# Heavy and light experts interleaved chunk by chunk, with each finished expert's output added into xa through PSUM

## The chip, the cores and the metric

The kernel runs on one core of one Trainium2 chip. The metric is the device time of one execution in microseconds (us). A core has five engines with an instruction queue each: TensorE (PE in the profile, its weight loads are PEld), VectorE (DVE), ScalarE (ACT), GpSimd (POOL) and SyncE (SP), which here only issues transfers. Each engine works through its own queue in order and waits on semaphores for the others.

## What is computed

Two residual layers over 256 tokens of width 1024. Each has a mixer (attention and a recurrent branch), then a channel mixer: dense in layer 0, eight experts with the top two chosen per token in layer 1. The change is in the expert part:

```python
logits = (xf @ router_w).astype(jnp.float32)
top_vals, top_idx = lax.top_k(logits, TOP_K)
top_w = jax.nn.softmax(top_vals, axis=-1)
comb = jnp.sum(jax.nn.one_hot(top_idx, N_EXPERTS, dtype=jnp.float32) * top_w[..., None], axis=1)
out = jnp.zeros((b * s, d), jnp.float32)
for e in range(N_EXPERTS):
    ye = (jax.nn.silu(xf @ w_gate[e]) * (xf @ w_up[e])) @ w_down[e]
    out = out + comb[:, e:e + 1] * ye
# then: layer_norm(DEEPNORM_ALPHA * x + out)
```

w_gate and w_up are 1024 x 3584 for each expert, w_down is 3584 x 1024, all in float32.

## The kernel before

**Weights.** All weights come in units of 128 x 2048 f32 (1 MB). SyncE fetches unit k into one of eight slots of `stage` once unit k-8 is used. Every unit is then split in two: ScalarE rounds it to `head` (`split`, L552 to L556, four slots, so it waits until TensorE has used unit k-4), and VectorE writes the remainder over the stage slot as `rest` (L923 to L927). TensorE multiplies with both parts and so keeps nearly float32 accuracy.

**Chunks.** An expert is 14 chunks of 256 hidden columns, and a chunk is three units: two for gate and up (one per half of the model width) and one for down. A heavy expert (up to 128 tokens) takes three matmuls per block, head x head, rest x head and head x rest (`three`, L1516): 24 for gate and up and 12 for down. A light expert (up to 64 tokens, positions 1, 3, 5, 7) puts the token heads and the token rests side by side in one 128-wide block and needs two matmuls per block (`gate_up_light`, `down_light`): 16 and 8. It pays for this with a copy of the lower half out of PSUM by ScalarE (`lower_half`, L615) and one matmul that adds it to the upper half (`fold`, L1760).

**Order.** Positions 0 to 7 run one after the other: 14 chunks of a heavy expert, 14 of a light one, and so on, 112 chunks. Which expert stands at a position is worked out from the token counts at run time (`RANKING`, spread over the first eight chunks). In chunk c the engines do this, and the order is written by hand:

- TensorE (L1960 to L2007): wait for hid(c), turn hid(c), gate and up of chunk c+1, then any extra work, wait for hT(c), down of chunk c (with the fold of c+1 between its two halves if c+1 is light).
- ScalarE (L818 to L844): extra work, head of the down unit of c, hT head of c, heads of the two gate/up units of c+2, silu of c+1.
- VectorE (L1430 to L1454): the same units' rests in the same order, then `hid` of c+1 (silu x up). `hid` of a heavy chunk is L968, of a light one L981.

**Extra work.** The tokens of an expert are picked out of all tokens by matmuls with a 0/1 matrix `sel` (`gather`: eight pieces per set of experts, one per chunk; ScalarE takes a piece to `xg_sum` and `xg_head`, L786 and L796, VectorE makes `xg_rest`). `sel` is turned (`turn_sel`) and used to weigh the output. A finished expert's output stands in PSUM banks 4 and 5; ScalarE and VectorE take it out as `ye_head` and `ye_rest` (L772, L1388), and in the next expert's first chunk `scatter` (L1893) adds it with eight matmuls into four PSUM blocks (banks 2, 3, 6, 7), which stay occupied through all experts. In the last expert four matmuls with the identity (L1989) add `xa`, the scaled residual, to the same blocks. The last norm reads the sum from PSUM.

Of the kernel before, what the change touches and what calls it, by code (L numbers as in the profile page):

```python
# [19 lines left out]
F32 = mybir.dt.float32  # L20
# [39 lines left out]
SETS = ((0,), (1, 2), (3, 4), (5, 6), (7,))  # L60
SET_OF = {e: (s, a) for s, members in enumerate(SETS) for a, e in enumerate(members)}
SELT_AT = 1
PIECES_AT = (5, EXPERT_CHUNKS + 1, EXPERT_CHUNKS + 1, EXPERT_CHUNKS + 1, 0)
# [4 lines left out]
RESIDUAL_AT = 5  # L68
GATHER_AT = ((2, 0), (3, 0), (6, 0), (7, 0), (4, 0), (5, 0), (2, 256), (3, 256))
FLAG_AT = 20  # L70
MOE_CHUNKS = EXPERTS * EXPERT_CHUNKS

# [29 lines left out]
def build(nc, t, out):  # L102
    with ExitStack() as ctx:
# [179 lines left out]
        count_taken, order_ready, tile_gated = sem("count_taken"), sem("order_ready"), sem("tile_gated")  # L283
        ident_rounded, lower_taken, folded = sem("ident_rounded"), sem("lower_taken"), sem("folded")
# [8 lines left out]

        PIECES = len(SETS) * KD

# [12 lines left out]

        def gathered(again, s, k):
# [5 lines left out]
            return ps[:, 1, 2 * CAP:2 * CAP + n]  # L315
# [37 lines left out]
        def expert_unit(u):  # L353
# [4 lines left out]
            if c == MOE_CHUNKS - 1 or i == 2:  # L358
                e, j = divmod(c, EXPERT_CHUNKS)
                return e, min(3 * j + 4, EXPERT_UNITS - 1)  # L360
            e, j = divmod(c + 1, EXPERT_CHUNKS)
# [6 lines left out]
        def expert_done(again, e):  # L368

            k0 = UNIT_MOE + again * EXPERTS * EXPERT_UNITS  # L370
            return k0 + EXPERT_UNITS * (e + 1) + (2 if e < EXPERTS - 1 else 0)
# [5 lines left out]
        def light(again, c):  # L377

            return not again and c // EXPERT_CHUNKS in LIGHT

        LIGHT_CHUNKS = [c for c in range(MOE_CHUNKS) if c // EXPERT_CHUNKS in LIGHT]
# [4 lines left out]

        def weights_at(s):

            return SELT_AT + len(SETS[s])

        def set_and_chunk(c):

            s, a = SET_OF[c // EXPERT_CHUNKS]
            return s, c - SETS[s][0] * EXPERT_CHUNKS
# [154 lines left out]
        def _(act):  # L549
# [213 lines left out]
            def ye_heads(again, e):  # L763

                act.wait_ge(slot_w_ready, again * len(SETS) + SET_OF[e][0] + 1)
                act.wait_ge(xa_ready, 3)
                for h in range(2):
# [4 lines left out]
                    act.activation(ye_head[:, h * 512:(h + 1) * 512], ps[:, 4 + h, :], ACT.Copy,  # L772
# [9 lines left out]
            def xg_gain(again, s, k):  # L782

                n = len(SETS[s]) * CAP
                act.wait_ge(xg_ps, piece_of(again, s, k) + 1)
                act.activation(xg_sum[:, k, 0:n], gathered(again, s, k), ACT.Identity, scale=vec(1, "ln1_g", k),  # L786
                               bias=vec(1, "ln1_b", k)).then_inc(xg_gained_act, 1)

            def xg_heads(again, s, k):

                n = len(SETS[s]) * CAP
# [4 lines left out]
                act.activation(xg_head[:, s % 2, k, 0:n], xg_sum[:, k, 0:n], ACT.Copy).then_inc(xg_h, 1)  # L796

            def experts(again):
# [19 lines left out]
                for c in range(MOE_CHUNKS):  # L818
                    s, j = set_and_chunk(c)
                    if SELT_AT < j <= weights_at(s):  # L820
                        e = SETS[s][j - SELT_AT - 1]
                        act.wait_ge(selT_ps, again * EXPERTS + e + 1)
                        act.activation(selT[:, e % 2, :], ps[:, 1, 2 * CAP:4 * CAP], ACT.Copy
                                       ).then_inc(selT_ready, 1)
# [1284 lines left out]
```

## Time and profile before

| what | us |
|---|---|
| median of 3 runs | 1366.07 (1363.22 to 1370.33) |
| the profiled execution, its own time | 1368.55 |
| its span | 1366.7 |
| TensorE matmul busy | 1280.3 (94%) |
| TensorE weight load busy | 982.0 (72%) |
| VectorE busy | 1136.4 (83%) |
| ScalarE busy | 989.4 (72%) |
| DMA, mean over the span | 309 GB/s |

The span is the time between the first and the last instruction on the chip. A matmul row lasts some 0.39 us while the next one starts 0.23 us later, as matmuls are pipelined, so the busy share of TensorE says little, and start-to-start distances are what to read. The same holds to a smaller degree for ScalarE and VectorE, whose rows overlap by some 0.1 us. The expert part runs from 403 to 1352 us. In what follows h(c) is the start of `hid` of chunk c on VectorE, of which there is one for each of the 112 chunks.

### The profile page before, as it was taken

The numbers are of one execution on the slowest core, as the hardware profiler recorded it, in microseconds if no ns is written. First come the engines' busy times: TensorE is split into PE (matmuls) and PEld (weight loads), VectorE is DVE, ScalarE is ACT, GpSimd is POOL, SyncE is SP. The second block draws the span as 40 slices with busy tenths as digits, with TensorE's granted clock in tenths as the row PEclk, the third lists the DMA queues.
The fourth block names the chain that finished last, engine by engine and source line by source line (L and its number), as shares of the span: only waits on it lengthen the run. The fifth ranks groups of instructions, "written<-read, shape, count | busy, mean of one in ns | idle before, by whom it ended". The sixth has DMA issues, their size and how long they took to land.

```text
span 1366.7 us, 16145 instructions
## 1 busy us (share of the span) xinstructions
PE 1280.3 (94%) x6018; PEld 982.0 (72%) x6018; DVE 1136.4 (83%) x1052; ACT 989.4 (72%) x1020; POOL 66.7 (5%) x49
## 2 busy tenths in 40 slices
PE   9999999989988999988999988899998889999995
PEld 7977888879867887555888755588875558886553
DVE  6786754469779998899888998988898998889997
ACT  5756333366756778788787888878788887778884
POOL 2001500005001010000000000000000000000000
PEclk9999999999999999999999999999999999999999
DMA  9643655545328899999999999999999999999992
GB/s 355 258 141 137 223 185 187 187 152 183 126 91 306 322 358 370 368 400 411 358 355 360 378 393 359 416 352 358 363 375 382 380 413 352 357 365 374 405 402 86
DMA packets 59763, 421.76 MB, mean 309 GB/s; under 512 B 6896, under 2 KB 7056, under 8 KB 9504
## 3 DMA queue, kind: packets, MB, share of 16 engines
q1 hardware_dynamic: 57440, 413.16, 78.8%
q0 software_dynamic: 1856, 7.37, 1.6%
q8 instruction: 50, 0.82, 0.2%
q14 instruction: 33, 0.27, 0.1%
q10 hardware_dynamic: 384, 0.13, 0.0%
HBM read 418.02 MB, written 2.62 MB: 308 GB/s over the span
## 4 chain that ended last, share of the span: by engine, by line
PE 66%; DVE 22%; ACT 7%; DMA 2%; issue 2%; ACTq 0%; SPq 0%; DVEq 0%
DVE rest L926 17%; PE ps L1518 16%; PE ps L1520 16%; PE ps L1519 16%; ACT head L555 5%; PE ps L1754 4%; PE ps L1756 4%; DMA xa<-x 2%; PE ps L1779 1%; PE ps L1889 1%; PE ps L1809 1%; PE ps L1811 1%; PE ps L1763 1%; PE ps L1611 1%; DVE hid L981 1%
## 5 line engine op out<-in xcount | busy, mean ns | idle before, releaser
L926 DVE TENSOR_TENSOR rest<-stage,head 128x2048 fp32r<-128x2048 f32 x391 | 905.5, 2331 | 117.7 <-ACT head L555 116.5
L555 ACT ACTIVATE head<-stage 128x2048 fp32r<-128x2048 f32 x391 | 742.9, 1910 | 57.8 <-PE ps L1520 37.5
L1754 PE MATMUL ps<-head,xg_head 128*128 128x512 f32 x448 | 187.4, 418 | 0.0
L1756 PE MATMUL ps<-rest,xg_head 128*64 128x512 f32 x448 | 181.8, 406 | 0.0
L1518 PE MATMUL ps<-head,xg_head 128*128 128x512 f32 x448 | 181.0, 404 | 0.0
L1520 PE MATMUL ps<-head,xg_rest 128*128 128x512 f32 x448 | 175.9, 393 | 0.0
L1519 PE MATMUL ps<-rest,xg_head 128*128 128x512 f32 x448 | 175.7, 392 | 0.0
L1518 PE MATMUL ps<-head,hT_head 128*128 128x512 f32 x312 | 122.9, 394 | 0.0
L1519 PE MATMUL ps<-rest,hT_head 128*128 128x512 f32 x312 | 121.7, 390 | 0.0
L1520 PE MATMUL ps<-head,hT_rest 128*128 128x512 f32 x312 | 121.6, 390 | 0.0
L1754 PEld LDWEIGHTS ps<-head,xg_head 128*128 128x128 f32 x448 | 87.6, 195 | 43.8 <-issue 4.9
L622 ACT ACTIVATE hT_head<-ps 128x256 fp32r<-128x256 f32 (+1 forms) x67 | 28.2, 420 | 100.0 <-PE ps L1779 97.0
L1520 PEld LDWEIGHTS ps<-head,xg_rest 128*128 128x128 f32 x448 | 84.7, 189 | 18.4
L1518 PE MATMUL ps<-head,xT_head 128*128 128x512 f32 x240 | 95.8, 399 | 1.6 <-DVE xT_rest L1107 1.0
L1519 PEld LDWEIGHTS ps<-rest,xg_head 128*128 128x128 f32 x448 | 85.2, 190 | 16.2
L1809 PE MATMUL ps<-head,hT_head 128*128 128x512 f32 x224 | 96.0, 429 | 0.7 <-DVE hT_head L1355 0.7
L1518 PEld LDWEIGHTS ps<-head,xg_head 128*128 128x128 f32 x448 | 85.0, 190 | 16.2
L1520 PE MATMUL ps<-head,xT_rest 128*128 128x512 f32 x240 | 94.3, 393 | 0.0
L1519 PE MATMUL ps<-rest,xT_head 128*128 128x512 f32 x240 | 94.2, 392 | 0.0
L1811 PE MATMUL ps<-rest,hT_head 128*64 128x512 f32 x224 | 88.5, 395 | 0.0
L599 ACT ACTIVATE act_sb<-ps 128x256 f32<-128x256 f32 (+1 forms) x66 | 27.5, 417 | 72.0 <-PE ps L1520 72.0
L1756 PEld LDWEIGHTS ps<-rest,xg_head 128*64 128x64 f32 x448 | 62.4, 139 | 18.3
(261 smaller groups left out, 1627.8 us busy)
## 6 DMA issues: line engine op xcount, KB each, us to landing
stage<-units SPq DMA_DIRECT2D x391, 1024.0 KB, 6.7
ln_rows<-ln_g POOLq DMA_DIRECT2D x4, 512.0 KB, 5.3
ln_rows<-ln_b POOLq DMA_DIRECT2D x4, 512.0 KB, 7.4
rel_bias_by_distance<-rb_rows POOLq DMA_DIRECT2D x1, 1536.0 KB, 11.1
xT_in<-x_channels SPq DMA_DIRECT2D x2, 512.0 KB, 6.8
xa<-x SPq DMA_DIRECT2D x1, 1024.0 KB, 22.3
bias<-rel_bias_by_distance POOLq DMA_DIRECT2D x1, 1024.0 KB, 12.3
out<-xa SPq DMA_DIRECT2D x4, 256.0 KB, 2.0
```

The lines of the kernel that those rows point to most:

```text
L555: act.activation(head[:, k % HEAD_SLOTS, :], stage[:, k % STAGE_SLOTS, :], ACT.Copy).then_inc(head_ready, 1)
L599: act.activation(act_sb[:, 0:banks, :], ps[:, 0:banks, 0:FC], ACT.Silu).then_inc(act_ready, 1)
L622: act.activation(turned_head(g)[:, :, 0:banks * P], ps[:, bank, :].rearrange("p (k s) -> p k s", k=2)[:, :, 0:banks * P], ACT.Copy).then_i ...
L926: dve.tensor_tensor(rest[:, k % STAGE_SLOTS, :], stage[:, k % STAGE_SLOTS, :], head[:, k % HEAD_SLOTS, :].bitcast(F32), ALU.subtract).then ...
L981: dve.tensor_tensor(hid[0:HALF_CAP, 0, :], act_sb[0:HALF_CAP, 0, :], ps[0:HALF_CAP, 0, FC:2 * FC], ALU.mult).then_inc(hid_ready, 1)
L1518: pe.matmul(dst, lhs_head, rhs_head, start=start, stop=False, skip_group_check=True)
L1519: pe.matmul(dst, lhs_head, rhs_rest, start=False, stop=False, skip_group_check=True)
L1520: return pe.matmul(dst, lhs_rest, rhs_head, start=False, stop=stop, skip_group_check=True)
L1754: pe.matmul(ps[:, 0, :], xg_head[:, s % 2, n, a * CAP:(a + 1) * CAP], wh, start=(n == 0), stop=False, skip_group_check=True)
L1756: last = pe.matmul(ps[0:HALF_CAP, 0, :], xg_head[:, s % 2, n, a * CAP:a * CAP + HALF_CAP], wr, start=False, stop=False, skip_group_check=True)
L1809: pe.matmul(ps[:, 4 + h, :], turned_light(g)[:, f, :], wh, start=(start and f == 0), stop=False, skip_group_check=True)
L1811: last = pe.matmul(ps[0:HALF_CAP, 4 + h, :], turned_light(g)[:, f, 0:HALF_CAP], wr, start=False, stop=(stop and f == 1), skip_group_check= ...
```

## The change

The 112 chunks are put in another order, by the list `ORDER`: first eight chunks of heavy expert 0, then one light and one heavy chunk in turn (48 pairs), then the last eight chunks of light expert 7. Two experts are thus open at a time. The down blocks of even positions stand in banks 2 and 3, those of odd positions in banks 4 and 5, and banks 6 and 7 are for pieces and for adding outputs. There is no room left for four blocks that stay, so a finished expert is added to `xa` at once: in four consecutive chunks one block each, `xa` through the identity, then the two matmuls with `selT`, and in the chunk after ScalarE copies the block back to `xa`. For the last two experts the blocks are kept in PSUM and the last norm reads them as before. Positions 0 and 1 get a set of their own; of the other sets two pieces are gathered per chunk, for four chunks, where it was one piece for eight. ScalarE's and VectorE's extra work now stands behind their hT step instead of ahead of the down unit's split. The ranking is done two to three chunks earlier.

```diff
+LEAD = 8
+HEAVY_LINE = [(2 * n, j) for n in range(PAIRS) for j in range(EXPERT_CHUNKS)]
+LIGHT_LINE = [(2 * n + 1, j) for n in range(PAIRS) for j in range(EXPERT_CHUNKS)]
+ORDER = HEAVY_LINE[:LEAD]
+for _light, _heavy in zip(LIGHT_LINE, HEAVY_LINE[LEAD:]):
+    ORDER += [_light, _heavy]
+ORDER += LIGHT_LINE[-LEAD:]
+SCATTER = {END[_e] + 2 + _b: (_e, _b) for _e in range(EXPERTS - 2) for _b in range(BLOCKS)}
+CLOSE = {END[EXPERTS - 2] + 2 + _n: divmod(_n, 2) for _n in range(BLOCKS)}
...
+            def take_tokens(again, e, b):
+                i, h = divmod(b, 2)
+                act.wait_ge(scattered, again * ADDS + BLOCKS * e + b + 1)
+                act.activation(xa[:, i, h * 512:(h + 1) * 512], ps[:, 6 + b % 2, :], ACT.Copy).then_inc(added, 1)
...
-                    if PIECES_AT[s] < j <= PIECES_AT[s] + KD and s < len(SETS) - 1:
-                        xg_gain(again, s + 1, j - PIECES_AT[s] - 1)
-                        xg_heads(again, s + 1, j - PIECES_AT[s] - 1)
                     if c < MOE_CHUNKS - 1:
                         split(k0 + 3 * c + 4)
-                    if c and c % EXPERT_CHUNKS == 0:
-                        ye_heads(again, c // EXPERT_CHUNKS - 1)
                     if light(again, c):
                         hT_light_heads(g0 + c)
                     else:
                         hT_heads(g0 + c, 1, 1)
+                    if c - 1 in TURN_SEL:
+                        take_selT(again, TURN_SEL[c - 1])
+                    for s, k in GATHER.get(c - 1, ()):
+                        xg_gain(again, s, k)
+                        xg_heads(again, s, k)
+                    if c - 1 in SCATTER:
+                        take_tokens(again, *SCATTER[c - 1])
+                    if c - 1 in END:
+                        ye_heads(again, END.index(c - 1))
...
+            def scatter(again, e, b):
...
+                dst = ps[:, 6 + b % 2, :]
+                pe.matmul(dst, ident[:, :], xa[:, i, cols], start=True, stop=False)
+                pe.matmul(dst, selT[:, e % 2, tok], ye_head[:, cols], start=False, stop=False)
+                pe.matmul(dst, selT[:, e % 2, tok], ye_rest[:, cols], start=False, stop=True).then_inc(scattered, 1)
```

`END[e]` is the place of expert e's last chunk in `ORDER`: 19, 34, 47, 62, 75, 90, 103, 111. `BLOCKS` is 4, `PAIRS` 4, `EXPERT_CHUNKS` 14. `xg_rests`, `ye_rests` and `slot_weights` on VectorE move in the same way as their partners on ScalarE.

What TensorE does with a finished expert. Before, between gate/up of a heavy chunk (ends with L1520 on `xg_rest`) and its own down step, the queue has all eight matmuls at once:

```order
L1520 MATMUL ps<-head,xg_rest 128x512
L1902 MATMUL ps<-ye_head,selT 128x512
L1904 MATMUL ps<-ye_rest,selT 128x512
L1902 MATMUL ps<-ye_head,selT 128x512
L1904 MATMUL ps<-ye_rest,selT 128x512
L1902 MATMUL ps<-ye_head,selT 128x512
L1904 MATMUL ps<-ye_rest,selT 128x512
L1902 MATMUL ps<-ye_head,selT 128x512
L1904 MATMUL ps<-ye_rest,selT 128x512
L1518 MATMUL ps<-head,hT_head 128x512
```

Now, in the first of the four chunks after expert 0: the end of gate/up of a light chunk (L1808), one block (L1974 is the one on `xa`), the first half of a heavy down step, and then the light chunk's fold (L1815):

```order
L1808 MATMUL ps<-rest,xg_head 64x512
L1974 MATMUL ps<-xa,ident 128x512
L1975 MATMUL ps<-ye_head,selT 128x512
L1976 MATMUL ps<-ye_rest,selT 128x512
L1569 MATMUL ps<-head,hT_head 128x512
L1570 MATMUL ps<-rest,hT_head 128x512
L1571 MATMUL ps<-head,hT_rest 128x512
L1569 MATMUL ps<-head,hT_head 128x512
L1570 MATMUL ps<-rest,hT_head 128x512
L1571 MATMUL ps<-head,hT_rest 128x512
L1815 MATMUL ps<-lower_half,ident_r 64x512
```

A block thus stands ahead of the fold in every second of these chunks, and the four blocks are spread over four chunks.

ScalarE's queue where pieces are taken. Before, in a heavy chunk, a piece stands between silu (L599) and the split of the down unit (L555):

```order
L599 ACTIVATE act_sb<-ps 128x256
L786 ACTIVATE xg_sum<-ps,par 128x256
L796 ACTIVATE xg_head<-xg_sum 128x256
L555 ACTIVATE head<-stage 128x2048
L622 ACTIVATE hT_head<-ps 128x2x128
L555 ACTIVATE head<-stage 128x2048 x2
```

Now two pieces stand behind the hT head (L657, a heavy chunk) and ahead of the two gate/up splits (L590 x2) and the lower half of the next, light chunk:

```order
L590 ACTIVATE head<-stage 128x2048
L657 ACTIVATE hT_head<-ps 128x2x128
L820 ACTIVATE xg_sum<-ps,par 128x256
L829 ACTIVATE xg_head<-xg_sum 128x256
L820 ACTIVATE xg_sum<-ps,par 128x256
L829 ACTIVATE xg_head<-xg_sum 128x256
L590 ACTIVATE head<-stage 128x2048 x2
L650 ACTIVATE lower_half<-ps 64x512
L652 ACTIVATE act_sb<-ps 64x256
```

The pieces moved from ahead of one split to ahead of two, and doubled per chunk. ScalarE's queue where an expert's blocks are written back, in three consecutive chunks of the new order:

```order
L813 ACTIVATE hT_head<-ps 128x2x64
L835 ACTIVATE xa<-ps 128x512
L590 ACTIVATE head<-stage 128x2048 x2
L634 ACTIVATE act_sb<-ps 128x256
L590 ACTIVATE head<-stage 128x2048
L657 ACTIVATE hT_head<-ps 128x2x128
L835 ACTIVATE xa<-ps 128x512
L590 ACTIVATE head<-stage 128x2048 x2
L650 ACTIVATE lower_half<-ps 64x512
```

The copies to `xa` (L835) are new and stand in the same place.

## Rows read from the trace of the kernel before

**Rows 1.** Windows (busy PE, PEld, DVE, ACT, POOL; PEclk, DMA, GB/s): light expert, heavy, one chunk

```profile
541.00:653.00 112.00, 100.17 (x405) 62.84 (x404) 103.62 (x78) 94.96 (x88) 0.00 (x0) 0.97 0.98 392
653.00:776.00 123.00, 122.64 (x566) 100.43 (x566) 108.55 (x89) 97.38 (x90) 0.00 (x0) 1.00 0.96 360
...
574.00:583.00 9.00, 7.89 (x27) 4.96 (x27) 8.45 (x12) 6.39 (x7) 0.00 (x0) 0.81 0.94 367
```

**Rows 2.** Timeline of DVE (start us, duration us): h(0), h(7), h(103), h(111):

```profile
410.88 0.41 DVE L968 TENSOR_TENSOR hid<-act_sb,ps 128x256 f32<-128x256 f32 x1
...
478.49 0.41 DVE L968 TENSOR_TENSOR hid<-act_sb,ps 128x256 f32<-128x256 f32 x1
...
1286.72 0.41 DVE L981 TENSOR_TENSOR hid<-act_sb,ps 64x256 f32<-64x256 f32 x1
...
1347.99 0.41 DVE L981 TENSOR_TENSOR hid<-act_sb,ps 64x256 f32<-64x256 f32 x1 [1.16 <-ACT act_sb L617]
```

**Rows 3.** Timeline of DVE, heavy chunks: with one gathered piece, then plain:

```profile
670.82 0.41 DVE L968 TENSOR_TENSOR hid<-act_sb,ps 128x256 f32<-128x256 f32 x1
...
679.75 0.41 DVE L968 TENSOR_TENSOR hid<-act_sb,ps 128x256 f32<-128x256 f32 x1
...
750.55 0.41 DVE L968 TENSOR_TENSOR hid<-act_sb,ps 128x256 f32<-128x256 f32 x1
...
758.96 0.41 DVE L968 TENSOR_TENSOR hid<-act_sb,ps 128x256 f32<-128x256 f32 x1
```

**Rows 4.** Timeline of DVE, plain light chunks, with one down unit's rest:

```profile
1326.39 0.40 DVE L981 TENSOR_TENSOR hid<-act_sb,ps 64x256 f32<-64x256 f32 x1
...
1333.81 0.41 DVE L981 TENSOR_TENSOR hid<-act_sb,ps 64x256 f32<-64x256 f32 x1
1334.70 2.29 DVE L926 TENSOR_TENSOR rest<-stage,head 128x2048 fp32r<-128x2048 f32 x1 [0.49 <-ACT head L555]
...
1341.51 0.41 DVE L981 TENSOR_TENSOR hid<-act_sb,ps 64x256 f32<-64x256 f32 x1
```

**Rows 5.** Timeline of PE, same light chunk: turn, first down matmul, fold:

```profile
1334.36 0.31 PE L1770 MATMUL ps<-ident,hid 64*128 64x64 f32 x2 [0.79 <-DVE hid L981]
...
1338.42 0.39 PE L1809 MATMUL ps<-head,hT_head 128*128 128x512 f32 x1
...
1339.44 0.45 PE L1763 MATMUL ps<-lower_half,ident_r 64*64 64x512 f32 x1
```

**Rows 6.** Timeline of ACT, same light chunk: silu behind the fold:

```profile
1339.92 0.38 ACT L617 ACTIVATE act_sb<-ps 64x256 f32<-64x256 f32 x1 [0.55 <-PE ps L1763]
```

**Rows 7.** Timeline of DVE, from light chunk 27 to heavy chunk 28:

```profile
644.53 0.41 DVE L981 TENSOR_TENSOR hid<-act_sb,ps 64x256 f32<-64x256 f32 x1
...
652.59 0.41 DVE L968 TENSOR_TENSOR hid<-act_sb,ps 128x256 f32<-128x256 f32 x1
653.32 2.29 DVE L926 TENSOR_TENSOR rest<-stage,head 128x2048 fp32r<-128x2048 f32 x1 [0.31 <-ACT head L555]
```

**Rows 8.** Timeline of ACT, the same place: silu of chunk 28:

```profile
651.09 0.39 ACT L599 ACTIVATE act_sb<-ps 128x256 f32<-128x256 f32 x1 [0.74 <-PE ps L1520]
```

**Rows 9.** Timeline of DVE, from heavy chunk 41 to light chunk 42:

```profile
767.37 0.41 DVE L968 TENSOR_TENSOR hid<-act_sb,ps 128x256 f32<-128x256 f32 x1
...
775.45 0.41 DVE L981 TENSOR_TENSOR hid<-act_sb,ps 64x256 f32<-64x256 f32 x1
```

**Rows 10.** Timeline of PE, last expert: xa through the identity:

```profile
1291.31 1.02 PE L1989 MATMUL ps<-xa,ident 128*128 128x512 f32 x2
```

**Rows 11.** Timeline of ACT: taking a piece, then the next split:

```profile
678.72 0.57 ACT L786 ACTIVATE xg_sum<-ps,par 128x256 f32<-128x256 f32 x1
...
679.65 1.90 ACT L555 ACTIVATE head<-stage 128x2048 fp32r<-128x2048 f32 x1
```

**Rows 12.** Timeline of ACT: taking out a finished expert's heads:

```profile
653.18 1.26 ACT L772 ACTIVATE ye_head<-ps,slot_w 128x512 fp32r<-128x512 f32 x2
```

**Rows 13.** Timeline of DVE: taking out a finished expert's rests:

```profile
655.53 1.40 DVE L1388 SCALAR_TENSOR_TENSOR ye_rest<-ps,slot_w,ye_head 128x512 fp32r<-128x512 f32 x2
```

More of the change, by code:

```diff
@@ L59 @@
 CAP = P
[L60 to L63, printed above, removed]
+SETS = ((0,), (1,), (2, 3), (4, 5), (6, 7))
+PAIRS = EXPERTS // 2
 LIGHT = (1, 3, 5, 7)
@@ L377, in light @@
         def light(again, c):
-            return not again and c // EXPERT_CHUNKS in LIGHT
-        LIGHT_CHUNKS = [c for c in range(MOE_CHUNKS) if c // EXPERT_CHUNKS in LIGHT]
+            return not again and ORDER[c][0] in LIGHT
+        LIGHT_CHUNKS = [c for c in range(MOE_CHUNKS) if ORDER[c][0] in LIGHT]
         def light_count(c):
             return LIGHT_CHUNKS.index(c) + 1
[L387 to L394, printed above, removed]
         block = ctx.enter_context(nc.Block())
@@ L1781, in turn_hidden, with down @@
                 last.then_inc(hT_ps, 1)
-            def down(k, g, start, stop, tiles, halves=(0, 1)):
+            def down(k, g, start, stop, tiles, halves=(0, 1), bank=4):
                 pe.wait_ge(hT_ready, g + 1)
@@ new lines, in close @@
+            def close(again, i, h):
+                e = EXPERTS - 2
+                pe.wait_ge(selT_ready, again * EXPERTS + e + 2)
+                pe.wait_ge(ye_ready, 2 * (again * EXPERTS + e) + 2)
+                pe.wait_ge(added, (again + 1) * ADDS)
+                cols = slice(h * 512, (h + 1) * 512)
+                dst = ps[:, 2 + 4 * i + h, :]
+                tok = slice(i * P, (i + 1) * P)
+                pe.matmul(dst, ident[:, :], xa[:, i, cols], start=True, stop=False, skip_group_check=True)
+                pe.matmul(dst, selT[:, e % 2, tok], ye_head[:, cols], start=False, stop=False, skip_group_check=True)
+                pe.matmul(dst, selT[:, e % 2, tok], ye_rest[:, cols], start=False, stop=False, skip_group_check=True)
@@ L1901, in scatter @@
                         dst = ps[:, 2 + 4 * i + h, :]
[L1902 removed]
+                        pe.matmul(dst, selT[:, e % 2, tok], ye_head[:, cols], start=False, stop=False,
                                   skip_group_check=True)
[L1904 to L1905 removed]
@@ L1906, in scatter, with turn_sel @@
-                        if e == EXPERTS - 1:
-                            last.then_inc(summed, 1)
-            def turn_sel(again, a):
+                        pe.matmul(dst, selT[:, e % 2, tok], ye_rest[:, cols], start=False, stop=True,
+                                  skip_group_check=True).then_inc(summed, 1)
+            def turn_sel(again, e):
+                pe.wait_ge(sel_ready, again * len(SETS) + e // 2 + (2 if e else 1))
+                pe.wait_ge(xg_gained_act, gained_act_of(again, e // 2 + 1, KD - 1))
+                if e % 2:
+                    pe.wait_ge(selT_ready, again * EXPERTS + e)
+                if again or e > 1:
+                    pe.wait_ge(added, again * ADDS + max(e - 1, 0) * BLOCKS)
+                a = e % 2
@@ L1937, in experts @@
                 for k in range(KD):
-                    if again and k:
-                        pe.wait_ge(xg_gained_act, gained_act_of(again, 0, k - 1))
-                    elif k >= 6:
+                    if again and k >= 2:
+                        pe.wait_ge(xg_gained_act, gained_act_of(again, 0, k - 2))
+                    elif not again and k >= 6:
                         if k % 2:
@@ L1982, in experts @@
                                 gate_up(k0 + 3 * c + 2 + half, half, *x_of(c + 1))
-                    next_light = not last and light(again, c + 1)
-                    if inside == 0 and e:
-                        scatter(again, e - 1)
-                    if not again and e == EXPERTS - 1 and RESIDUAL_AT <= inside < RESIDUAL_AT + 2 * TT:
-                        i, h = divmod(inside - RESIDUAL_AT, 2)
-                        pe.wait_ge(xa_ready, 3)
-                        pe.matmul(ps[:, 2 + 4 * i + h, :], ident[:, :], xa[:, i, h * 512:(h + 1) * 512],
-                                  start=False, stop=False, skip_group_check=True)
@@ new lines, in experts @@
+                    if c in CLOSE:
+                        close(again, *CLOSE[c])
+                    if c in TURN_SEL:
+                        turn_sel(again, TURN_SEL[c])
+                    if c in WEIGH:
+                        slot_weights(again, WEIGH[c])
+                    for s, k in GATHER.get(c, ()):
+                        gather_later(again, s, k)
+                    pe.wait_ge(hT_ready, g0 + c + 1)
+                    if j == 0 and e > 1:
+                        pe.wait_ge(ye_ready, 2 * (again * EXPERTS + e - 2) + 2)
@@ L2006, in experts @@
-                        if h == 0 and next_light:
+                            down(n, g0 + c, start, stop, [(0, slice(0, P))], (h,), down_bank(e))
+                        if h == 0 and not last and light(again, c + 1):
                             fold(c + 1)
-                scatter(again, EXPERTS - 1)
+                scatter_last(again)
             pe.wait_ge(warm_ready, 1)
```

213 lines of the change are left out of this document (129 added, 84 removed).

## The prediction

> **What bounds the kernel now.** I read the windows first, one for a light and one for a heavy expert [rows 1]: the light one takes 112.0 us, the heavy one 123.0. In the heavy one TensorE is busy all the time (122.6 of 123.0). In the light one no engine is: PE 100.2, VectorE 103.6, ScalarE 95.0 of 112.0. The obvious hope for the change is that each kind fills the other's gaps, so I priced a chunk of each kind from the timelines, by the distance between two starts of `hid`, h(c) to h(c+1).
>
> A heavy chunk without extra work takes 8.41 us (758.96 - 750.55 [rows 3]) and TensorE never pauses in it. Two light ones take 15.12 us (1326.39 to 1341.51 [rows 4]), 7.56 each. So a plain pair takes **15.97 us** today.
>
> A light chunk is not bound by an engine but by a ring through all of them. From h = 1333.81: turn on TensorE at 1334.36 (0.55 later), first down matmul at 1338.42, fold at 1339.44 [rows 5], silu at 1339.92 [rows 6]. The row of the silu is 0.38 long and the next split starts 0.28 after it, the down unit's head takes 1.9, and the next rest can start on VectorE. From a down unit's rest (1334.70) to the next `hid` (1341.51) VectorE needs 6.81 [rows 4], three splits in a row with hT between. This ring covers two chunks.
>
> **The plain pair after the change.** I walk the same ring through alternating chunks. Light to heavy is in the trace already, where an expert changes: h(27) = 644.53, `hid` of heavy 28 at 652.59, its down unit's rest at 653.32 [rows 7], with its silu at 651.09 in between [rows 8]. So h to h is 8.06 us and h to the rest's start 8.79. Behind it VectorE needs 6.81 plus 0.14 for the heavier hT row, 6.95, to the light chunk's `hid`. A pair is 8.79 + 6.95 = **15.74 us**. The check that TensorE keeps up: heavy 8.41; light 4.06 (1334.36 to 1338.42) + 8 down matmuls at 0.23 + 0.58 for the fold = 6.48; together 14.9, so it idles 0.8 per pair. VectorE needs the 6.81 and 6.95 and twice 0.33 for `hid`, 14.4. The gain is 0.23 us per pair, 48 pairs: 11 us, against 1.1 per pair if TensorE's own 14.9 were the bound. The part is bounded below by 14.9 and above by 16.14, if heavy to light costs the 8.08 that the change of expert shows (767.37 to 775.45 [rows 9]; three others read the same), where TensorE still had a backlog of 0.4.
>
> **Blocks added to xa.** 24 blocks (six experts, four each). The matmul through the identity has a row of 1.02 for its two passes [rows 10]; less the 0.16 by which every 0.39 row overlaps the next at 0.23, it is 0.86. With two matmuls at 0.23 a block is 1.32 on TensorE, 31.7 us in all, where six scatters of eight matmuls (6 x 8 x 0.23 = 11 us) stood. Walked through four consecutive chunks: in the chunks with a light gate/up the block stands ahead of the fold, so silu and the down unit's head come 1.32 later; in the others TensorE's backlog takes over, since 14.9 + 2.64 = 17.5 exceeds 15.74. Five chunks (light, heavy, light, heavy, light) come to 43.5 instead of 39.1: +4.4 per expert, **26.4 us**. The copy back to `xa` is half of the 1.26 row of L772 [rows 12], some 0.6 of ScalarE ahead of two splits; the backlog of TensorE hides it, and without that cover it would be 24 x 0.4. Lower bound: 24 x 1.32 less the idle 0.4 per chunk, 22; upper bound 24 x (1.32 + 0.4), 41.
>
> **Gathered pieces.** Three sets with two pieces per chunk. On TensorE a piece is the 8.93 - 8.41 = 0.52 of [rows 3]. ScalarE needs 0.93 for one (678.72 to 679.65 [rows 11]), so 1.86 per chunk, now ahead of the two gate/up splits. VectorE asks for the first of them 2.4 us after its own down rest began, when ScalarE has just come to the pieces. In the walk h to h becomes 9.3 to 9.4 instead of 8.06 and 7.68, in four chunks: with the fold of a light chunk waiting for `lower_half` behind it all, five chunks cost 46.2 instead of 39.1: +7.1 per set, **21.3 us**. Lower bound: the price on TensorE less its idle time, 24 x 0.52 - 12 x 0.4 = 8; upper bound 12 x 1.86 = 22.
>
> **The rest of the middle.** A finished expert taken out: 1.14 us on ScalarE and 1.32 on VectorE [rows 12, 13] ahead of the same splits; +1.2 in each of six chunks, 7.2 (0 if it falls into waits). Turning and weighing `sel`, selecting, slot weights: 20 small steps of 0.3 on the busy engines, 6. Overflow count: 1.5. The middle, h(7) to h(103), is 48 x 15.74 + 26.4 + 21.3 + 7.2 + 6 + 1.5 = **817.9**, today 808.2 (478.49 to 1286.72 [rows 2]).
>
> **The ends.** h(0) to h(7) is 67.6 today and has one piece; now all eight pieces of set 1 stand there (7 x 0.5 on TensorE), while the ranking no longer meets in one chunk: 69.6. h(103) to h(111), eight light chunks, is 61.3; an expert taken out (+1.2) and blocks of 1.32 instead of 0.86 ahead of the fold, of which half counts per chunk of a two-chunk ring (+1.1), make 63.6. What comes behind h(111) and ahead of h(0) stays.
>
> **The sum.** 69.6 + 817.9 + 63.6 = 951.1 against 937.1: **+14 us**. Made against the profiled execution (1368.55, span 1366.7) that is 1382.6; it stood 2.5 above the median of 1366.07, so the forecast for the median is **1380**.
>
> **The clock.** In the light expert TensorE's granted clock is 0.97 in the mean, and one chunk shows 0.81 [rows 1]: for some of it the clock was at 1.2 instead of 2.4 GHz, in a chunk in which TensorE was busy for 7.9 of 9.0 us, between waits for `hid`. The three light experts 1, 3 and 5 lose some 3 us each by this, and the alternation removes that; the sum has it already, as both sides are counted by plain chunks. In the chunks with two pieces TensorE will idle some 1.5 us per pair; should the clock fall there, it costs 1 us a time, up to 10.
>
> The Trainium skill (page Perfetto Trace Analysis, section Optimization Strategy) says that a kernel whose most-contended engine changes over time may be improved by interleaving those regimes. By that rule the pair would cost what its most-contended engine needs. It is the first rival.
>
> **Rivals.**
> 1. *Interleaving works as engines would have it:* TensorE binds throughout, 14.9 per pair, 48 x 0.84 = 40 less: 1340. For it: TensorE has gaps in light chunks and none in heavy ones. Against it: the 8.06 and 8.79 at the change of expert are latency, not load. Chance 0.06.
> 2. *The pairs are as walked, but the extra work fits into waits* and costs only its price on TensorE: blocks 22, pieces 8, the rest 2: 32 instead of 62, so 1350. For it: ScalarE is idle for some 2.5 us per pair. Against it: those waits lie ahead of silu, the pieces behind hT. Chance 0.12.
> 3. *Half of it fits:* 1365, a wash. Chance 0.2.
> 4. *Slower still:* TensorE's backlog at the end of every heavy chunk makes the next light one 8.08 instead of 7.68: 48 x 0.4 = 19, so 1399. It decides as soon as TensorE ends a heavy chunk later than 0.55 after h. Chance 0.1.
> 5. The forecast, 1372 to 1391: chance 0.52.
>
> **How the numbers follow.** The range takes in the forecast, rivals 2 and 3 and part of 4: 1346 to 1397. About 0.5% (6.8 us) is what a measurement of this kernel can tell from no change. Faster by more than that (under 1359): rivals 1 and 2 and a little of 3, 0.2. Within it (1359 to 1373): most of 3 and the lower edge of the forecast, 0.22. Slower: 0.58.
>
> **What would show it.** h to h in plain pairs near 8.06 and 7.68, and no PEclk below 1.0 in the middle; in chunks with pieces 9.3, with the wait of VectorE's rest for ScalarE's head as the largest; in chunks with a block 8.7 with TensorE busy throughout. The prediction is wrong if plain pairs take under 15.3 or over 16, or if chunks with pieces stay under 8.5.

## The result and the profile after

| what | before | after |
|---|---|---|
| median of 4 runs each, us | 1364.64 (1362.92 to 1370.33) | 1382.33 (1380.83 to 1383.88) |
| ratio | | 1.0112, 95% from 1.0078 to 1.0146 |
| span of the profiled execution, us | 1366.7 | 1382.1 |
| TensorE matmul busy, us | 1280.3 | 1303.6 |
| VectorE's wait ahead of `rest`, us | 117.7 | 125.3 |
| DMA, mean over the span, GB/s | 309 | 305 |

The changed kernel is slower by 1.1%; beside 19 more runs of the kernel before, its repeat is slower by 1.4%. The later executions of the kernel before fall into two groups, 35 from 1360.57 to 1365.76 us with a mean granted clock of 0.981 to 0.986 and 19 from 1368.21 to 1371.71 with 0.975 to 0.981, and the profiled one (1368.55, clock 0.980) belongs to the slower group. The page of after shows where to look first:

```profile
span 1382.1 us, 16348 instructions
...
PE 1303.6 (94%) x6066; PEld 984.7 (71%) x6066; DVE 1136.3 (82%) x1052; ACT 991.0 (72%) x1044; POOL 66.5 (5%) x49
...
L968 DVE TENSOR_TENSOR rest<-stage,head 128x2048 fp32r<-128x2048 f32 x391 | 903.1, 2332 | 125.3 <-ACT head L590 124.1
L590 ACT ACTIVATE head<-stage 128x2048 fp32r<-128x2048 f32 x391 | 738.2, 1910 | 43.4 <-PE ps L1571 33.2
```

TensorE has 23 us more of busy time, its share stays at 94%, and VectorE's wait for ScalarE's head is no shorter than before. The alternation was to fill waits, and the largest one has grown.

The windows of after (busy PE, PEld, DVE, ACT, POOL; PEclk, DMA, GB/s) are, in this order, for chunks with pieces, chunks with blocks, plain chunks, and one stretch of the tail, to be read against [rows 1]:

```profile
552.00:590.00 38.00, 34.34 (x156) 24.95 (x155) 32.91 (x33) 32.59 (x36) 0.00 (x0) 1.00 0.92 345
604.00:650.00 46.00, 44.60 (x185) 31.35 (x186) 39.15 (x28) 36.21 (x35) 0.00 (x0) 1.00 0.94 355
650.00:730.00 80.00, 76.40 (x327) 54.43 (x326) 74.67 (x53) 65.80 (x59) 0.00 (x0) 1.00 1.00 401
...
1315.00:1325.00 10.00, 9.70 (x33) 5.90 (x33) 7.55 (x6) 5.86 (x6) 0.00 (x0) 0.83 0.88 324
```

With blocks TensorE is busy nearly throughout (44.60 of 46), with pieces no engine is (TensorE 34.34 and VectorE 32.91 of 38). In the plain chunks the DMA queues are at their highest share.

The starts of `hid` in after, timeline of VectorE (start us, duration us). First h(0), h(7), h(103) and h(111), which answer to [rows 2]; between them a stretch with pieces, one with blocks and one of plain chunks:

```profile
413.02 0.41 DVE L1010 TENSOR_TENSOR hid<-act_sb,ps 128x256 f32<-128x256 f32 x1
...
481.32 0.41 DVE L1010 TENSOR_TENSOR hid<-act_sb,ps 128x256 f32<-128x256 f32 x1
...
541.23 0.41 DVE L1023 TENSOR_TENSOR hid<-act_sb,ps 64x256 f32<-64x256 f32 x1
...
551.21 0.42 DVE L1010 TENSOR_TENSOR hid<-act_sb,ps 128x256 f32<-128x256 f32 x1
...
560.67 0.40 DVE L1023 TENSOR_TENSOR hid<-act_sb,ps 64x256 f32<-64x256 f32 x1
...
612.41 0.41 DVE L1023 TENSOR_TENSOR hid<-act_sb,ps 64x256 f32<-64x256 f32 x1 [0.45 <-ACT act_sb L652]
...
621.08 0.42 DVE L1010 TENSOR_TENSOR hid<-act_sb,ps 128x256 f32<-128x256 f32 x1
...
630.12 0.41 DVE L1023 TENSOR_TENSOR hid<-act_sb,ps 64x256 f32<-64x256 f32 x1
...
655.80 0.42 DVE L1010 TENSOR_TENSOR hid<-act_sb,ps 128x256 f32<-128x256 f32 x1
...
663.47 0.41 DVE L1023 TENSOR_TENSOR hid<-act_sb,ps 64x256 f32<-64x256 f32 x1
...
671.53 0.42 DVE L1010 TENSOR_TENSOR hid<-act_sb,ps 128x256 f32<-128x256 f32 x1
...
1297.95 0.42 DVE L1010 TENSOR_TENSOR hid<-act_sb,ps 128x256 f32<-128x256 f32 x1
...
1363.60 0.41 DVE L1023 TENSOR_TENSOR hid<-act_sb,ps 64x256 f32<-64x256 f32 x1 [1.21 <-ACT act_sb L652]
```

- **Plain pair:** 671.53 - 655.80 = 15.73, in two steps of 7.67 and 8.06. [Rows 3] and [rows 4] made 15.97 of it before.
- **With pieces:** 9.98 and 9.46 here; the five chunks from h(13) to h(18) take 45.95.
- **With blocks:** 8.67 and 9.04 here; the five chunks from h(21) to h(26) take 43.48.
- **Stages:** h(0) to h(7) 68.3 (before 67.6), the middle 816.6 (808.2), h(103) to h(111) 65.6 (61.3). The sum is 950.6 against 937.1, 13.5 more. Of the span's 15.4, another 2.1 stand ahead of h(0), which came at 413.02 instead of 410.88 (behind h(111) it is 0.2 less); in twelve later profiles of the changed kernel and its variants h(0) lies anywhere from 411.13 to 415.35, and nothing here explains that.
- **The clock:** in after the granted clock is 1.00 in all but three of the chunks. It falls in h(0) to h(1) (9.62 long, clock 0.82), in h(9) to h(10) (8.66, 0.80) and in h(105) to h(106) (9.38, 0.82). In the repeat of the same kernel only the last of these falls is there, the first of the chunks takes 8.11 and the second, with the one behind it, 15.72 instead of 17.28. The sum from h(0) to h(111) is 947.4 there, in the stages 66.8, 815.0 and 65.6.

What is waited for in the plain chunks of after, view of waits from 656 to 719 us (total us, times, longest):

```profile
DVE rest L968 <- ACT head L590: 4.4, 12, 0.7
ACT head L590 <- PE ps L1571: 3.7, 4, 0.9
ACT act_sb L652 <- PE ps L1815: 3.1, 4, 0.8
ACT act_sb L634 <- PE ps L1571: 3.0, 4, 0.7
```

Each engine waits a little for another in each of the eight chunks, and none waits for long. No line of that view names a transfer, although the DMA share is 1.00. This fits a ring through all engines and not one engine that binds; the transfers are not it either as far as the rates show, since 401 GB/s go here and 421 went in light chunks before (591.1 to 621.1 us). The test of the ring is the extra load below.

### The profile page after: what moved, and what is told of

Same layout as the page of the kernel before. It is cut to its first block, busy times and chain, and to the rows that moved or that the text cites. A ratio compares the mean times of both kernels' runs of the same rounds, so it can differ in the third digit from the quotient of the medians.

```text
span 1382.1 us, 16348 instructions
## 1 busy us (share of the span) xinstructions
PE 1303.6 (94%) x6066; PEld 984.7 (71%) x6066; DVE 1136.3 (82%) x1052; ACT 991.0 (72%) x1044; POOL 66.5 (5%) x49
## 4 chain that ended last, share of the span: by engine, by line
PE 60%; DVE 26%; ACT 9%; issue 2%; DMA 2%; POOL 0%; DVEq 0%; ACTq 0%; POOLq 0%
DVE rest L968 20%; PE ps L1569 13%; PE ps L1571 12%; PE ps L1570 12%; ACT head L590 7%; PE ps L1806 4%; PE ps L1808 4%; PE ps L1861 1%; PE ps L1974 1%; PE ps L1863 1%; PE ps L1831 1%; PE ps L1822 1%; DMA rel_bias_by_distance<-rb_rows 1%; DMA bias<-rel_bias_by_distance 1%; PE ps L1815 1%
## 5 line engine op out<-in xcount | busy, mean ns | idle before, releaser
L968 DVE TENSOR_TENSOR rest<-stage,head 128x2048 fp32r<-128x2048 f32 x391 | 903.1, 2332 | 125.3 <-ACT head L590 124.1
L590 ACT ACTIVATE head<-stage 128x2048 fp32r<-128x2048 f32 x391 | 738.2, 1910 | 43.4 <-PE ps L1571 33.2
L1806 PE MATMUL ps<-head,xg_head 128*128 128x512 f32 x448 | 182.6, 408 | 0.0
L1569 PE MATMUL ps<-head,xg_head 128*128 128x512 f32 x448 | 181.5, 405 | 0.0
L1808 PE MATMUL ps<-rest,xg_head 128*64 128x512 f32 x448 | 177.9, 397 | 0.0
L657 ACT ACTIVATE hT_head<-ps 128x256 fp32r<-128x256 f32 (+1 forms) x67 | 28.2, 420 | 120.0 <-PE ps L1831 120.0
L1806 PEld LDWEIGHTS ps<-head,xg_head 128*128 128x128 f32 x448 | 85.3, 190 | 39.2 <-issue 1.6
L1569 PEld LDWEIGHTS ps<-head,xg_head 128*128 128x128 f32 x448 | 84.4, 188 | 19.3
L1569 PEld LDWEIGHTS ps<-head,hT_head 128*128 128x128 f32 x312 | 58.5, 188 | 23.7 <-issue 12.1
```

Of the source, the lines that this page charges most:

```text
L590: act.activation(head[:, k % HEAD_SLOTS, :], stage[:, k % STAGE_SLOTS, :], ACT.Copy).then_inc(head_ready, 1)
L657: act.activation(turned_head(g)[:, :, 0:banks * P], ps[:, bank, :].rearrange("p (k s) -> p k s", k=2)[:, :, 0:banks * P], ACT.Copy).then_i ...
L968: dve.tensor_tensor(rest[:, k % STAGE_SLOTS, :], stage[:, k % STAGE_SLOTS, :], head[:, k % HEAD_SLOTS, :].bitcast(F32), ALU.subtract).then ...
L1569: pe.matmul(dst, lhs_head, rhs_head, start=start, stop=False, skip_group_check=True)
L1806: pe.matmul(ps[:, 0, :], x[:, n, a * CAP:(a + 1) * CAP], wh, start=(n == 0), stop=False, skip_group_check=True)
L1808: last = pe.matmul(ps[0:HALF_CAP, 0, :], x[:, n, a * CAP:a * CAP + HALF_CAP], wr, start=False, stop=False, skip_group_check=True)
```

## The experiments

Times are medians of 4 to 10 runs. They are set against the changed kernel's 1382.33, or against the 1381.57 of the same kernel in the second group. The kernel before scatters more than the change of most variants (single runs from 1361 to 1372, medians of the three groups 1368.21, 1363.16 and 1363.84), so variants are compared with the changed kernel, and the ratio to the kernel before is given beside it.

### Blocks without the identity matmul

```diff
-                pe.matmul(dst, ident[:, :], xa[:, i, cols], start=True, stop=False)
-                pe.matmul(dst, selT[:, e % 2, tok], ye_head[:, cols], start=False, stop=False)
+                pe.matmul(dst, selT[:, e % 2, tok], ye_head[:, cols], start=True, stop=False)
```

> The changed kernel without the matmul of xa through the identity in its 24 blocks, so earlier sums and the residual are left out of xa. My theory (a block costs by its place on TensorE ahead of the fold and by the copy to xa ahead of two splits): TensorE gets back 24 x 0.86 = 20.6 us, but the copies stay and by the same walk still cost some 0.5 us per chunk, so 14 us less than the changed kernel. Rival (the blocks cost what TensorE spends): 20 us less. Rival (blocks are hidden): no change.

Measured: 1362.55, ratio 0.9969 (0.9947 to 0.9991), 19.8 less than the changed kernel. That would be 24 x 0.83, nearly the whole price of the instruction on TensorE (0.86 each, from [rows 10]), but the profile of this run has none of the three falls of the clock. Counted in the chunks with blocks alone, the variant gains 3.2 per expert for three experts and 3.0 for the other three, 18.4 in all or 24 x 0.77. Expected were 14.

### No blocks at all

```diff
                     if c - 1 in SCATTER:
-                        take_tokens(again, *SCATTER[c - 1])
...
                     if c in SCATTER:
-                        scatter(again, *SCATTER[c])
```

(with the waits on both sides that belonged to them)

> The changed kernel without its 24 blocks: neither the three matmuls nor the copy to xa, so the outputs of six experts are left out. My theory: 26 us less than the changed kernel (4.4 per expert), which puts it 9 us under the kernel before. Rival (six scatters of eight matmuls are the fair comparison, and lockstep alone is worth nothing): it only falls to the kernel before.

Measured: 1356.41, ratio 0.9925 (0.9904 to 0.9947), 25.9 less, close to what the sum has for the blocks (26.4). In the profiles it is 4.35 per expert for three experts and 3.9 for the other three, 24.8. The three kernels side by side give the price by parts. Timelines of VectorE at the same place, first without the identity:

```profile
611.15 0.41 DVE L1023 TENSOR_TENSOR hid<-act_sb,ps 64x256 f32<-64x256 f32 x1
...
619.48 0.41 DVE L1010 TENSOR_TENSOR hid<-act_sb,ps 128x256 f32<-128x256 f32 x1
...
627.61 0.41 DVE L1023 TENSOR_TENSOR hid<-act_sb,ps 64x256 f32<-64x256 f32 x1
```

and without blocks:

```profile
610.88 0.41 DVE L1021 TENSOR_TENSOR hid<-act_sb,ps 64x256 f32<-64x256 f32 x1
...
618.97 0.41 DVE L1008 TENSOR_TENSOR hid<-act_sb,ps 128x256 f32<-128x256 f32 x1
...
626.63 0.40 DVE L1021 TENSOR_TENSOR hid<-act_sb,ps 64x256 f32<-64x256 f32 x1
```

The pair takes 17.71 with full blocks, 16.46 without the identity, 15.75 without blocks. Over the five chunks from h(21) to h(26) it is 43.48, 40.32 and 39.13: of the 4.35 per expert, 3.2 are the identity and 1.2 the other two matmuls with the copy back.

### The addition on VectorE instead of the identity

VectorE adds PSUM to `xa` itself; TensorE's identity matmul and ScalarE's copy go. The same sum is computed.

```diff
+            def add_tokens(again, e, b):
+                i, h = divmod(b, 2)
...
+                dve.tensor_tensor(xa[:, i, h * 512:(h + 1) * 512], xa[:, i, h * 512:(h + 1) * 512],
+                                  ps[:, 6 + b % 2, :], ALU.add).then_inc(added, 1)
...
-                act.activation(xa[:, i, h * 512:(h + 1) * 512], ps[:, 6 + b % 2, :], ACT.Copy).then_inc(added, 1)
...
-                pe.matmul(dst, ident[:, :], xa[:, i, cols], start=True, stop=False)
```

> The changed kernel with the 24 blocks added to xa by VectorE (xa + block, in its wait ahead of the down unit's rest) instead of by the identity matmul and ScalarE's copy. The sum is the same. My theory: TensorE is left with 0.46 per block, VectorE's 0.67 falls into a wait of 0.4 to 0.8, so some 1.2 us remain per expert of 4.4: 19 us less than the changed kernel, a little under the kernel before. Rival (VectorE is the nearest to a bound, 14.4 of 15.74 per pair, so its 0.67 counts in full): 10 us less.

Measured: 1360.03, ratio 0.9968 (0.9949 to 0.9987), 21.5 less. Timeline of VectorE in it, with the new instruction:

```profile
611.99 0.41 DVE L1021 TENSOR_TENSOR hid<-act_sb,ps 64x256 f32<-64x256 f32 x1
612.32 0.67 DVE L1448 TENSOR_TENSOR xa<-xa,ps 128x512 f32<-128x512 f32 x1
...
620.28 0.42 DVE L1008 TENSOR_TENSOR hid<-act_sb,ps 128x256 f32<-128x256 f32 x1
...
628.15 0.41 DVE L1021 TENSOR_TENSOR hid<-act_sb,ps 64x256 f32<-64x256 f32 x1
```

It begins as soon as `hid` has ended, where VectorE would wait for ScalarE's head. In the stretch from 604 to 640 that wait is 1.0 us in all here; it is 3.3 in the variant without the identity. The pair is 16.16, 0.3 less than with the two copies on ScalarE (16.46) and 0.4 more than without blocks (15.75). Over five chunks it is 39.77 against 39.13, so of the four additions' 2.7 us and TensorE's eight matmuls together at most 0.6 shows.

### A load of 0.6 us on ScalarE, once on the ring and once in its wait

Two copies of 128 x 256 on ScalarE in each of the 48 pairs: right behind the heavy chunk's silu, or between the two gate/up splits, where ScalarE waits for TensorE.

```diff
+            def pad():
+                act.activation(act_sb[:, 1, :].rearrange("p (a b) -> p a b", a=2), slots[:, :].unsqueeze(1).to_broadcast([P, 2, P]), ACT.Copy)
+                act.activation(hid[:, 1, :].rearrange("p (a b) -> p a b", a=2), slots[:, :].unsqueeze(1).to_broadcast([P, 2, P]), ACT.Copy)
...
+                            if LEAD <= c < MOE_CHUNKS - LEAD:
+                                pad()
```

> The changed kernel with two small extra copies on ScalarE (0.28 us apart, some 0.57 together), 48 times, behind the silu of every heavy chunk of the middle. Theory of the ring (a plain pair is 8.79 to the down unit's rest plus 6.95 to the next hid): they lie on the ring and cost 0.57 in each of the 30 pairs without blocks or pieces, 15 to 20 us more. Rival (a pair is bound by TensorE or VectorE, ScalarE is idle for 2.5 us per pair): under 3 us more.

```diff
+                    if LEAD <= c < MOE_CHUNKS - LEAD and not light(again, c + 1):
+                        pad()
```

> The same 48 times two copies, but between the splits of the two gate/up units ahead of a heavy chunk, where ScalarE waits some 0.9 us for TensorE. Theory of the ring: 0 to 3 us more than the changed kernel. Rival (ScalarE's load counts wherever it stands): the same as with the copies behind silu.

Measured: behind silu 1392.23, 9.9 more; in the wait 1384.26, 1.9 more. Timeline of VectorE with the load behind silu, plain chunks:

```profile
672.16 0.41 DVE L1016 TENSOR_TENSOR hid<-act_sb,ps 128x256 f32<-128x256 f32 x1
...
680.43 0.41 DVE L1029 TENSOR_TENSOR hid<-act_sb,ps 64x256 f32<-64x256 f32 x1
...
688.50 0.41 DVE L1016 TENSOR_TENSOR hid<-act_sb,ps 128x256 f32<-128x256 f32 x1
```

The pair is 16.34, 0.61 more, which is what the two copies add to ScalarE's queue (each next row starts 0.30 after). ScalarE is idle for 2.8 us per pair (65.80 busy of 80 in the window of after), and still every bit of the load shows. In the wait the same load leaves the pair at 15.74 (from 656.22 to 671.96). So the ring is what binds a plain pair; if the transfers alone had bound it, the first load would have been free as well. The total grew by only 9.9 and not by 48 x 0.6 = 29, since TensorE binds in the chunks with blocks, and by the profiles the load shows in full in 14 to 16 pairs: 16 x 0.61 = 9.8.

### Pieces taken later on ScalarE

The two pieces are moved from behind the hT head to between the two gate/up splits (heavy next chunk) or behind `lower_half`, where ScalarE waits for the fold (light next chunk); VectorE's part moves one chunk later.

```diff
-                    for s, k in GATHER.get(c - 1, ()):
-                        xg_gain(again, s, k)
-                        xg_heads(again, s, k)
...
+                    def extra():
+                        for s, k in GATHER.get(c - 1, ()):
+                            xg_gain(again, s, k)
+                            xg_heads(again, s, k)
...
-            def silu_light(used, c):
+            def silu_light(used, c, extra):
...
+                extra()
```

> The changed kernel with the same two pieces per chunk, but ScalarE takes them where it waits (between the gate/up splits ahead of a heavy chunk, behind lower_half ahead of a light one), and VectorE makes their rests one chunk later, ahead of the down unit's rest. My theory (a piece costs by its place in the ring): a pair with pieces falls from 19.1 to 17.1 us, 6 pairs, 11 us less than the changed kernel. Rival (ScalarE's 1.86 us per chunk or TensorE's 1.04 set the price): no change.

Measured: 1384.35, ratio 1.0159 (1.0141 to 1.0176), 2.8 more than the repeat of the changed kernel. A gain of 11 was expected and there is none. Timeline of TensorE and of ScalarE at the first piece chunks, then the window around them:

```profile
555.47 0.48 PE L1951 MATMUL ps<-sel,xt_head 128*128 128x256 f32 x2 [1.69 <-ACT xg_sum L821]
...
560.43 0.38 ACT L653 ACTIVATE act_sb<-ps 64x256 f32<-64x256 f32 x1 [3.76 <-PE ps L1822]
```

```profile
550.00:560.00 10.00, 8.12 (x32) 5.49 (x31) 7.15 (x6) 6.43 (x8) 0.00 (x0) 0.83 0.95 389
...
557.00:559.00 2.00, 2.00 (x8) 1.61 (x7) 0.15 (x1) 0.00 (x0) 0.00 (x0) 0.50 0.98 414
```

The next pieces go into the same PSUM banks 6 and 7. TensorE gathers them ahead of its down step, and now it stands still for 1.69 us until ScalarE has taken the last ones. Behind the gather stand down and the fold, behind the fold silu: ScalarE waits 3.76 us for what its own late step held up. Some 1.5 to 2 us of that are the clock, which stands at 0.50 behind the wait: the first gather to the fold takes 4.5 us here, and gather and half the down step take 2.4 in after. That chunk is 11.72 long where after has 9.46. The third set of the combination below shows the same move at a clock of 1.00: TensorE waits 1.7 us at the bank, ScalarE 2.2, and the chunk is 10.17. There the eight chunks around the set take 71.95, against 71.86 with the addition on VectorE alone. So without the fall of the clock the move comes out even, and with it the three sets of this variant lose 1.2, 1.7 and 1.5 us. The chunk from 570.42 to 578.36, behind which no gather follows, takes 7.94 instead of 9.45, so the move works there.

### The same with the gather behind the fold, and the gather alone

```diff
-                    for s, k in GATHER.get(c, ()):
-                        gather_later(again, s, k)
...
+                    for s, k in GATHER.get(c, ()):
+                        gather_later(again, s, k)
```

(on TensorE, from ahead of the down step to behind it)

> Pieces taken in ScalarE's waits as in the run before, and TensorE now gathers behind the down step of the chunk instead of ahead of it. There TensorE had stood 1.7 us for a PSUM bank that ScalarE emptied late, with the fold behind it. My theory: with the gather behind the fold that wait is gone, and a pair with pieces comes to 17.3 to 17.6 us instead of 19.1: 8 us less than the changed kernel (1382). Rival (ScalarE's and TensorE's load of the pieces sets the price wherever they stand): no change.

> The changed kernel with only the gathers behind the down step on TensorE; ScalarE takes the pieces where the changed kernel does. My theory (ScalarE's 1.86 us ahead of two splits is the price): 0 to 3 us less. Rival (the gather ahead of the fold is the price): 8 us less.

Measured: both moves together 1376.78, ratio 1.0075 (1.0048 to 1.0102), 5.6 less than the changed kernel and 4.8 less than its repeat, where 8 were expected. TensorE's alone 1384.51, 2.2 to 2.9 more, no gain. In the profile of both moves the clock falls in the same three chunks as in after, and there the middle is 7.3 shorter, 3.0, 2.2 and 2.2 in the three sets. Timeline of VectorE with both moves:

```profile
541.76 0.41 DVE L1030 TENSOR_TENSOR hid<-act_sb,ps 64x256 f32<-64x256 f32 x1
...
551.31 0.41 DVE L1017 TENSOR_TENSOR hid<-act_sb,ps 128x256 f32<-128x256 f32 x1
...
559.25 0.41 DVE L1030 TENSOR_TENSOR hid<-act_sb,ps 64x256 f32<-64x256 f32 x1
```

The pair is 17.49 instead of 19.44, and the middle 809.4 instead of 816.6. So the place of the pieces behind TensorE's gather was what cost time in piece chunks, as the sum had it for ScalarE, and it needs TensorE's gather to move with it. VectorE's part moved together with ScalarE's in both variants; what each of the two is worth alone was not tried. TensorE's own work for a pair with four pieces, 14.9 + 4 x 0.52 = 17.0, would be the next limit.

### Blocks behind the fold

```diff
-                    if c in SCATTER:
-                        scatter(again, *SCATTER[c])
...
+                    if c in SCATTER:
+                        scatter(again, *SCATTER[c])
```

(on TensorE, again to behind the down step)

> The changed kernel with the 24 blocks behind the chunk's down step on TensorE, nothing else moved. My theory (in these chunks TensorE is the bound, 14.9 + 2.64 = 17.5 per pair, and the fold behind a block matters little): 0 to 3 us less than the changed kernel. Rival (a block costs because it delays the fold and with it the ring): 10 us less or more.

Measured: 1384.61, 2.3 to 3.0 more, no gain. Waits from 612 to 656, first of after, then of this variant:

```profile
DVE rest L968 <- ACT head L590: 6.6, 8, 1.4
ACT act_sb L652 <- PE ps L1815: 4.4, 3, 2.2
```

```profile
DVE rest L968 <- ACT head L590: 7.3, 11, 1.2
...
ACT act_sb L652 <- PE ps L1815: 1.1, 2, 0.5
```

ScalarE's wait for the fold falls from 4.4 to 1.1, and the five chunks take 43.64 instead of 43.48: the place of the block makes no difference where TensorE is nearly full.

### Two combinations

Late pieces on ScalarE (without the later gather) together with the addition on VectorE:

> Both of the two edits (pieces in ScalarE's waits, blocks added by VectorE). If they are independent terms of the sum, 30 us less than the changed kernel, 1352, and 1% under the kernel before. Rival (both fill the same waits): no less than the better one alone.

Measured: 1364.21, ratio 1.0002 (0.9983 to 1.0022), 4.2 more than with the addition alone. In the profiles the late place loses 0.9, 1.5 and 0.1 us in the three sets, where the last has no fall of the clock. Waits from 1035 to 1056, around that last set, show what the bank costs by itself:

```profile
ACT act_sb L653 <- PE ps L1832: 2.2, 1, 2.2
...
PE ps L1961 <- ACT xg_sum L821: 1.9, 2, 1.7
```

The last stage is 4.4 longer, with falls in two of its chunks: that part is not the pieces.

The addition on VectorE, the pieces late on ScalarE and VectorE, and the gather behind the down step:

> The edits together: blocks added to xa by VectorE, pieces in ScalarE's waits, gathers behind the down step. If the terms add up: 22 us less for the blocks and 8 for the pieces, 1352, some 1% under the kernel before. Rival (VectorE, at 14.4 of 15.74 us per pair, has no room for both): no better than the kernel with the blocks on VectorE alone, 1360.

Measured: 1355.15, ratio 0.9929 (0.9907 to 0.9951), 26.4 under the repeat of the changed kernel and 0.7% under the kernel before. The two gains, 21.5 and about 5, add up; the kernels of this sum ran in different groups. The middle is 787.5, where the kernel before has 808.2. Its windows, pieces and blocks:

```profile
560.00:590.00 30.00, 28.42 (x127) 20.65 (x125) 28.20 (x27) 26.02 (x29) 0.00 (x0) 1.00 0.98 367
604.00:650.00 46.00, 45.32 (x197) 32.87 (x196) 44.17 (x34) 36.87 (x33) 0.00 (x0) 1.00 1.00 391
```

VectorE now works for 44.17 of 46 us in the block stretch, where it had 39.15 before the edits.

The repeat of the changed kernel beside the second group:

> The changed kernel once more, on the chip of the three runs beside it, so that they can be read against it: 1.01 times the kernel before.

Measured: 1381.57, ratio 1.0144 (1.0123 to 1.0165).

## Why the prediction was right, and where its steps were off

**The pair.** 15.74 forecast, 15.73 measured, with the two steps 8.06 and 7.67 as walked. The copies behind silu showed the reason: a plain pair is bound by the ring, and load off the ring is free in it (15.74). Only about 16 pairs are plain, however, so the 11 us from 48 pairs were never there in pure form; the sum came out because the other terms were counted as additions to 15.74.

**Rivals 1 to 4.** The first (TensorE binds, 1340) fell with the pair: 15.73 and not 14.9, and TensorE idle for 3.6 of 80 us in the plain chunks. The Trainium skill (page Perfetto Trace Analysis, section Optimization Strategy) says that interleaving regimes with different most-contended engines may improve a kernel. If a pair then cost what its busiest engine needs, 1.1 us a pair would come of it; this trace shows 0.24. Rivals 2 and 3 (extras in waits, 1350 and 1365) fell with 43.5 and 46 us for five chunks. As a picture of what could be had they were close: with the extra work really put into waits the kernel takes 1355. Rival 4 (heavy to light at 8.08) did not come, it is 7.67.

**Blocks, 26.4.** Measured 25.9 by taking them out, 24.8 in the chunks that have them. My walk let the place ahead of the fold cost time in light chunks. The late blocks show that the place is worth nothing; that TensorE's load sets the time fits the numbers (14.9 + 2.64 = 17.5 against 17.7 a pair). Both readings give 43.5, so the term was right by a mixed reason. The follow-up expectation that only 14 of it hang on the identity was wrong by 4 to 6: most of TensorE's 24 x 0.86 comes off.

**Pieces, 21.3.** Five chunks 45.95 for 46.2, four of them 9.98, 9.46, 9.23 and 9.45 for 9.3 to 9.4. The reason (the place ahead of two splits) stood, but my expectation that a late place alone gives 11 back missed a step: what TensorE does next with the same two banks, and that its clock may fall behind that wait. With the gather moved as well it gave 5 to 6 in the medians and 7.3 in the profiles.

**The rest of the middle, 14.7.** The finished experts taken out, the small steps and the overflow count were not taken apart by any run. What is left of the repeat's 815.0 behind 48 pairs, blocks and pieces is some 15, and 1.7 more in after, where the clock fell in one chunk.

**The ends.** h(0) to h(7) 68.3 for 69.6, and 66.8 in the repeat, where the clock does not fall behind h(0). The tail was mis-sized: 65.6 for 63.6. One chunk in it, h(105) to h(106), takes 9.38 with a clock of 0.82. In five variants whose edits do not reach that chunk it takes 7.81 to 7.85, with a clock of 1.00. That fall, 1.5 us, is most of the miss. I had priced falls only for chunks with two pieces, where none came (1.00 in the window from 552 to 590). The clock paragraph was right that alternation removes the falls of the light experts: the kernel before has six in the middle of its profile, the changed one has one or none.

**The total.** 951.1 forecast, 950.6 measured; the errors of -1.3, -1.3 and +2.0 cancel. That it comes so near is luck: the repeat of the same kernel has 947.4, with -2.8, -2.9 and +2.0, and without any fall of the clock after would have some 946. The sum is thus 4 to 5 high, and the forecast of 1380 for the median is 2.3 low. The forecast change was +14 and the medians moved by 17.7: the 2.1 ahead of h(0) were not in the sum, and the start of 1366.07 was the median of three runs of a kernel that reads 1361 to 1372, 1364 in the middle of all its runs.

## What to carry to other kernels

Before two kinds of work are interleaved, walk the chain from engine to engine through one period. If it is longer than the load of the busiest engine, alternation gains only the difference of the two chains, and what decides is where the extra work stands on that chain. Price what the new order forces on you (here an addition that had been free of extra matmuls) on the engine that is full where it lands, and look for the engine that waits there: an `add` of 0.67 us on VectorE replaced 0.86 on TensorE and 0.6 on ScalarE and gave back 21 us in 24 blocks. Before a step is moved into a wait, ask who reuses the buffer that it empties, since that engine's queue may stand ahead of the very thing that was being waited for.

## What was unexpected of the hardware

- TensorE's clock fell to its lower level behind short waits, and the same waits did not always bring the fall. In after TensorE idled 0.93 us at the fold and then 1.51 us at the turn, ahead of h(105) to h(106). Windows of 2 us in it:

```profile
1311.00:1313.00 2.00, 1.07 (x5) 0.44 (x4) 2.00 (x2) 1.44 (x4) 0.00 (x0) 1.00 1.01 397
1313.00:1315.00 2.00, 0.80 (x4) 0.26 (x2) 2.00 (x2) 1.89 (x2) 0.00 (x0) 1.00 1.00 422
...
1317.00:1319.00 2.00, 2.00 (x6) 1.30 (x5) 1.80 (x3) 0.74 (x2) 0.00 (x0) 0.50 0.94 397
```

  TensorE is busy for 1.07 and 0.80 of 2 us, and then the clock stands at 0.50 of 2.4 GHz, that is 1.2, while it is busy all the time. The variant with the load in ScalarE's wait has the same code there and idles 0.93 and 1.53 us at the same two places:

```profile
1313.00:1315.00 2.00, 1.07 (x5) 0.47 (x4) 2.00 (x2) 1.45 (x4) 0.00 (x0) 1.00 1.02 430
1315.00:1317.00 2.00, 0.76 (x4) 0.23 (x2) 2.00 (x2) 1.85 (x2) 0.00 (x0) 1.00 1.00 422
...
1319.00:1321.00 2.00, 2.00 (x10) 1.42 (x9) 1.80 (x3) 1.98 (x2) 0.00 (x0) 1.00 0.96 406
```

  Its clock stays at 1.00 and the chunk takes 7.81 instead of 9.38. Of the thirteen profiles of the changed kernel and its variants, eight show the fall there and five do not. What decides is open.
- The wait of 1.69 us at one bank became 3.76 us on ScalarE and a chunk of 11.72 instead of 9.46 where the clock fell behind it, and 2.2 us and 10.17 where it did not. Gather, down and fold stand in one queue, so the wait is passed on; the rest is the clock.
- h(0) moves by 4 us between profiles of variants whose edits all lie behind it. What sets it stays open.

Also open: whether the pieces, spread over more chunks as before the change (one per chunk), would cost less than two per chunk. That was not tried.
